# Rotating the keys on VectorE, with ScalarE swapping their halves, in a hybrid decoder block

**Profile.** One profiled execution on the slowest core, in us unless ns is written; L12 is line 12 of the kernel. 1 busy time (PEld: TensorE's weight loads), 2 busy tenths in 40 slices (PEclk: granted clock), 3 DMA queues, 4 the chain that ended last, 5 costly groups with the idle time before them and its releaser, 6 DMA issues.

```text
span 1006.1 us, 9037 instructions; the slowest of 8 cores (996.6 to 1006.1 us)
## 1 busy us (share of the span) xinstructions
PE 824.0 (82%) x3520; PEld 629.0 (63%) x3520; DVE 809.5 (80%) x645; ACT 467.2 (46%) x388; POOL 127.3 (13%) x60
## 2 busy tenths in 40 slices
PE   2387788889988999999999887788977777777677
PEld 1366566677776777878778666556655555544455
DVE  2788889786899688987698598788887777777777
ACT  4222325123323234242221664776766666666664
POOL 0112221600232001430045010000000000000000
PEclk9999999889999999999999997999999999999999
DMA  8999999579989999879999799999999999999992
GB/s 270 308 344 333 344 346 336 205 250 325 330 281 335 346 337 340 299 270 308 352 316 330 252 332 341 347 333 336 347 346 323 348 347 338 336 346 344 326 355 117
DMA packets 45226, 319.93 MB, mean 318 GB/s; under 512 B 4992, under 2 KB 5376, under 8 KB 6656
## 3 DMA queue, kind: packets, MB, share of 16 engines
q1 hardware_dynamic: 44048, 316.69, 92.0%
q10 hardware_dynamic: 1136, 2.67, 1.0%
HBM read 318.82 MB, written 0.52 MB: 317 GB/s over the span
## 4 chain that ended last, share of the span: by engine, by line
issue 40%; PE 30%; DMA 12%; DVE 12%; ACT 2%; POOL 2%; SPq 1%; DVEq 0%; POOLq 0%; ACTq 0%
DMA early_ring<-stream 12%; PE bank L434 7%; DVE early_lo L1004 5%; DVE early_ring L1011 4%; PE bank L425 4%; PE bank L439 3%; PE bank L420 3%; PE bank L421 3%; PE bank L475 3%; ACT early_hi L792 2%; PE bank L532 2%; POOL k_t L1424 1%; PE bank L658 1%; PE bank L706 1%; PE bank L517 1%
## 5 line engine op out<-in xcount | busy, mean ns | idle before, releaser
L1004 DVE TENSOR_TENSOR early_lo<-early_ring,early_hi 128x2048 fp32r<-128x2048 f32 x102 | 238.1, 2339 | 84.9 <-ACT early_hi L792 84.5
L792 ACT ACTIVATE early_hi<-early_ring 128x2048 fp32r<-128x2048 f32 x102 | 195.0, 1913 | 220.6 <-DMA early_ring<-stream 160.1
L1011 DVE CUSTOM_DVE_ANT_0 early_ring<-early_ring,silu_c,vec 128x2048 f32<-128x2048 f32 x96 | 237.5, 2485 | 4.8 <-DMA early_ring<-stream 4.3
L434 PE MATMUL bank<-early_hi,h 128*128 128x512 f32 x512 | 139.2, 416 | 36.3 <-ACT early_hi L792 32.6
L434 PEld LDWEIGHTS bank<-early_hi,h 128*128 128x128 f32 x512 | 99.2, 198 | 65.8 <-ACT early_hi L792 35.5
L420 PE MATMUL bank<-h,early_hi 128*128 128x512 f32 x224 | 95.7, 427 | 4.2 <-ACT v_tok L806 4.2
L1004 DVE TENSOR_TENSOR early_lo<-early_ring,late_hi 128x2048 fp32r<-128x2048 f32 x36 | 81.9, 2287 | 14.6 <-ACT late_hi L792 14.6
L421 PE MATMUL bank<-h,early_hi 128*128 128x512 f32 x224 | 91.9, 410 | 0.0
L1004 DVE TENSOR_TENSOR late_lo<-late_ring,late_hi 128x2048 fp32r<-128x2048 f32 x35 | 79.4, 2286 | 11.5 <-ACT late_hi L792 11.5
L425 PE MATMUL bank<-h,early_lo 128*128 128x512 f32 x256 | 72.6, 406 | 7.0 <-DVE early_lo L1004 6.8
L792 ACT ACTIVATE late_hi<-early_ring 128x2048 fp32r<-128x2048 f32 x36 | 68.0, 1906 | 14.3 <-DMA early_ring<-stream 10.4
(11 more groups left out here) (170 smaller groups left out, 1171.3 us busy)
## 6 DMA issues: line engine op xcount, KB each, us to landing
early_ring<-stream SPq DMA_DIRECT2D x238, 1024.0 KB, 13.8
late_ring<-stream SPq DMA_DIRECT2D x46, 1024.0 KB, 28.0
silu_ring<-stream SPq DMA_DIRECT2D x12, 1024.0 KB, 27.7
x_sb<-x_t SPq DMA_DIRECT2D x4, 1024.0 KB, 16.2
silu_c<-c_row ACTq DMA_DIRECT2D x1, 1024.0 KB, 11.2
rot_sb<-rot ACTq DMA_DIRECT2D x1, 512.0 KB, 17.6
decay_sb<-decay ACTq DMA_DIRECT2D x1, 512.0 KB, 25.2
rot_sb<-rot SPq DMA_DIRECT2D x1, 512.0 KB, 14.5
```

Source lines behind the costliest of these rows:

```text
L434: pe.matmul(banks[tb][:], h[:, k, part + tb * P128:part + (tb + 1) * P128], hi[:, at:at + GW], start=k == 0 and part == H_HI, stop=False)
L792: nc.scalar.activation(w_hi(w), ring(s), ACT.Copy).then_inc(hi_ready, 1)
L1004: nc.vector.tensor_tensor(w_lo(w), ring(s), w_hi(w).bitcast(F32), ALU.subtract).then_inc(lo_ready, 1)
L1011: nc.vector.tensor_tensor_reduce(slot, slot, silu_c[:], 1.0, vec[:, V_B + a:V_B + a + 1], ALU.mult, ALU.add, mod[:, a:a + 1]).then_inc(dot ...
```

**Starting point.**

| | before |
|---|---|
| time, median of 3 runs | 1024.03 us (1020.45 to 1027.01) |
| span of the profiled execution | 1006.1 us |
| TensorE matmul busy | 824.0 us (82%) |
| VectorE busy | 809.5 us (80%) |
| ScalarE busy | 467.2 us (46%) |
| GpSimd busy | 127.3 us (13%), 60 instructions |
| weights' DMA queue | 316.69 MB, 92.0% of the 16 engines' span |

**Computes.**

```python
mod  = silu(c) @ w_ada + b_ada            # shifts, scales and gates
h    = modulate(rms_norm(x, norm1_w), sh1, sc1)
rq, rk, rv, rg, dq, dk, dv = split(h @ w_in)

def rotary(x, rot_dim, base):
    ...
    return concatenate([x1 * cos - x2 * sin, x2 * cos + x1 * sin, x[..., rot_dim:]])

y_ret = retention(rotary(rq), rotary(rk), rv)      # then GroupNorm and silu(rg)
y_dif = diff_attention(rotary(dq), rotary(dk), dv) # then RMSNorm per head
x = x + g1 * (concat(y_ret, y_dif) @ w_out)
x = x + g2 * (square(relu(modulate(rms_norm(x), sh2, sc2) @ w1)) @ w2)
out = rms_norm(x, final_norm_w)
```

**Patch.** ScalarE now copies the key's two halves, swapped, into `turn_b`. VectorE then multiplies `turn_b` by the sine in place, multiplies the key by the cosine, and subtracts (the sine table's sign is that of the other half). GpSimd keeps the small roots and the copies of `h`. In the first group VectorE now rotates key 3 after the remainder of the next chunk.

```diff
+            def swap_key(n, queries=0):
+                act.wait_ge(k_taken, n + 1)
+                if n > 0:
+                    act.wait_ge(k_ready, n)
+                if queries > 0:
+                    act.wait_ge(q_ready, queries)
+                key, lower, upper = k_t[:, n % GH], slice(0, HALF_HD), slice(HALF_HD, HD)
+                nc.scalar.activation(turn_b[lower], key[upper], ACT.Copy)
+                nc.scalar.activation(turn_b[upper], key[lower], ACT.Copy).then_inc(k_swapped, 1)
...
             take_keys(first_end, range(2))
+            swap_key(0)
             round_w("dq0", 3)
             take_keys(first_end, range(2, GH))
             round_w("dk1", 0)
+            swap_key(1)
             round_w("dq1", 0)
...
                         take_strips(d - 1)
+                    if d == 0:
+                        swap_key(2, 1)
                     round_w(*next_kv(unit, j))
+                    if d == 0:
+                        swap_key(3)
...
-            def after_dif_unit(unit, own, group):
+            def after_dif_unit(unit, own, group, queries):
                 for j in range(4):
                     round_w(own, j)
                     if j == 0:
                         take_strips(GH * group + GH - 1)
+                    swap_key(GH * (group + 1) + j, queries.get(j, 0))
                     round_w(*next_kv(unit, j))
...
-            after_dif_unit("dv1", "rq0", 0)
+            after_dif_unit("dv1", "rq0", 0, {0: 1, 1: 2})
...
-            after_dif_unit("rv0", "rg0", 1)
+            after_dif_unit("rv0", "rg0", 1, {1: 3, 2: 4})
...
             for j in range(4):
+                swap_key(GH * 3 + j)
                 round_w(*next_kv("rv1", j))
...
-            def swap_key(n):
+            def rotate_key(n):
                 key = k_t[:, n % GH]
-                dve.wait_ge(k_taken, n + 1)
                 dve.wait_ge(rot_landed, 16 if n < NDIF else 32)
-                if n > 0:
-                    dve.wait_ge(k_ready, n)
-                sin, lower, upper = rot_sb[:, 1], slice(0, HALF_HD), slice(HALF_HD, HD)
-                nc.vector.tensor_tensor(turn_b[lower], key[upper], sin[upper], ALU.mult)
-                nc.vector.tensor_tensor(turn_b[upper], key[lower], sin[lower], ALU.mult).then_inc(k_swapped, 1)
+                dve.wait_ge(k_swapped, n + 1)
+                nc.vector.tensor_tensor(turn_b[:], turn_b[:], rot_sb[:, 1], ALU.mult).then_inc(k_sin, 1)
+                nc.vector.tensor_tensor(key, key, rot_sb[:, 0], ALU.mult).then_inc(k_cos, 1)
+                dve.wait_ge(k_sin, n + 1)
+                dve.wait_ge(k_cos, n + 1)
+                nc.vector.tensor_tensor(key, key, turn_b[:], ALU.subtract).then_inc(k_ready, 1)
...
                         dve.wait_ge(q_ready, 1)
-                        swap_key(2)
+                        rotate_key(2)
                     else:
                         rest_w(own, j)
                     dot(a[0])
-                    if d == 0:
-                        swap_key(3)
                     dot(a[1])
                     rest_w(*next_kv(unit, j))
+                    if d == 0:
+                        rotate_key(3)
                     row_top(d)
...
-            def rotate_key(n):
-                pool.wait_ge(k_swapped, n + 1)
-                key = k_t[:, n % GH]
-                nc.gpsimd.tensor_tensor(key, key, rot_sb[:, 0], ALU.mult).then_inc(k_cos, 1)
-                pool.wait_ge(k_cos, n + 1)
-                nc.gpsimd.tensor_tensor(key, key, turn_b[:], ALU.add).then_inc(k_ready, 1)
```

More of the change, by code:

```diff
@@ L334, in block_kernel @@
         k_taken, v_taken, own_taken = sem("k_taken"), sem("v_taken"), sem("own_taken")
-        k_swapped, k_cos, k_ready = sem("k_swapped"), sem("k_cos"), sem("k_ready")
+        k_swapped, k_sin, k_cos, k_ready = sem("k_swapped"), sem("k_sin"), sem("k_cos"), sem("k_ready")
         own_turned, q_parts, q_sum, q_ready = sem("own_turned"), sem("q_parts"), sem("q_sum"), sem("q_ready")
@@ L1188, in _ @@
             rest_w("dq0", 2)
-            swap_key(0)
+            rotate_key(0)
             rest_w("dq0", 3)
-            swap_key(1)
+            rotate_key(1)
             rest_w("dk1", 0)
@@ L1235, in value_unit @@
                         dve.wait_ge(q_ready, 1)
-                    swap_key(GH * group + j)
+                    rotate_key(GH * group + j)
                     dot(a[1])
@@ L1418, in _ @@
                 nc.gpsimd.tensor_copy(h[:, k, TOK:TOK + OWN], h[:, k, H_COLS - OWN:]).then_inc(own_lo_ready, 1)
-            def rotate_key(n):
-                pool.wait_ge(k_swapped, n + 1)
-                key = k_t[:, n % GH]
-                nc.gpsimd.tensor_tensor(key, key, rot_sb[:, 0], ALU.mult).then_inc(k_cos, 1)
-                pool.wait_ge(k_cos, n + 1)
-                nc.gpsimd.tensor_tensor(key, key, turn_b[:], ALU.add).then_inc(k_ready, 1)
-            for n in range(GH):
-                rotate_key(n)
             for group in range(1, 4):
[L1431 to L1434, removed]
+                root(head_r, head_v, head_v_ready, group, head_r_ready)
             root(head_r, head_v, head_v_ready, 4, head_r_ready)
```

**After the run.** Faster: a run takes 0.51% less time than it did.

| | before | after |
|---|---|---|
| time, median of 20 runs each | 1024.92 us | 1020.63 us |
| ratio after / before | | 0.9949, 95% interval 0.9929 to 0.9969 |
| span of the profiled execution | 1006.1 us | 1016.9 us |
| granted clock of TensorE, cores 0 to 3 / 4 to 7 | 0.955 / 0.957 | 0.918 / 0.946 |

The change is worth 0.5%, about 5 us. So the two traces are compared by stages and by single instructions.

What follows compares the result with a forecast made beforehand. VectorE, TensorE and the weight stream were taken to bound the kernel in turn, VectorE at the first four keys. Adding 11 and 5 us and removing 8 and 19 us nets some 11 us, about 9 arriving: 1015 us, range 1006 to 1025 us.

Steps and rivals of the forecast that it cites:

- the case given the highest chance: Whole kernel: a time within 1% of before, chance 0.50, against 0.42 faster and 0.08 slower by over 1%.
- the point forecast: Whole kernel: 1015 us, with about 9 us of VectorE's saving arriving.
- VectorE sets the pace: First four keys, 196 to 212 us: VectorE busy 13.75 us of 16, TensorE 12.45 us with holes.
- VectorE's sum: All 16 keys: 11 and 5 us added, 8 and 19 us removed, net some 11 us less VectorE.
- The third operation: VectorE, 16 keys: one more operation each, 16 x 0.69 = 11 us added, full-height taking no longer than half-height.
- The end of sharing: VectorE beside GpSimd: about 17 of 32 GpSimd operations collide at 1.14 us, 19 us removed.
- The waits removed: VectorE before three of the first keys: waits of some 2.6 us each go, 8 us removed.
- The waits for ScalarE's swap: Four places where a query's rotation precedes the key: VectorE waits about 2 x 0.6 us each, 5 us added.
- The step that failed: From VectorE to the end: about 9 of 11 us arrive, most in first four keys, rest around next group.
- The forecast's other side: ScalarE's in-order swaps delay weight rounding: 16 x 1.2 us reach TensorE, less 7 us, 1036 us; slower by over 1%: 0.08.

**Why the forecast of 1015 us held in its range, and by what it was too low.**

The measured 1020.63 us lies within the forecast range of 1006 to 1025 us, the direction was right, and the case given the highest chance, a time within 1%, came. But the gain of the point forecast, 9 us, was nearly twice the measured one, about 5 us.

The main cause of the measured outcome is one pause of TensorE. While the first four keys were rotated, TensorE waited for VectorE's remainder of the second `dk1` weight chunk (weights of the second group's keys), 3.5 us in the median of the unedited kernel's cores (2.56 to 6.43 us), and behind the pause the clock was granted at half for some 6 us on the core that was looked at (0.50 from 203 to 209 us), where four matmuls took 2.07 us and not 1.20 us. The remainder was late because key 3's rotation stood in front of it: a wait for GpSimd, and a dot product and a remainder that ran 1.14 and 1.04 us longer beside GpSimd's work. The change takes that away twice, by moving key 3 behind the remainder and by taking GpSimd off the keys, and the stretch between the first and the second group's keys falls from 83 to 79 us. Each part is enough: with the move of key 3 alone, GpSimd still on every key, the kernel took 0.9953 of the time before (0.9924 to 0.9983), and with the first four keys off GpSimd in the old order also 0.9953 (0.9920 to 0.9985). With the first four keys new and the other twelve as before, it took 1020.54 us against 1026.57 us, as much as the full change brings; with only the twelve new, 1026.79 us, none of it.

Point by point:

- That VectorE sets the pace at the first four keys while TensorE has holes was right; it is the stretch that shrank.
- VectorE's sum, a net of 11 us less, came out, but by two misses that cancel, which is luck. The third operation, forecast as 11 us, was right: three operations of 691, 685 and 693 ns on 16 keys are 33.1 us, against 22.0 us before. The end of sharing, forecast as 19 us from one stretched dot product, was right for dot products and remainders (19.5 us from the busy times of their three groups that shrank), but the small operations on the heads' statistics, not in the forecast, lost another 4.0 us (one of them took 1.22 us beside GpSimd and 0.15 us without). The waits removed were 8.0 us, as said, though in other places: 6.6 us before three keys and 1.4 us before a query's rotation. The waits for ScalarE's swap were mis-sized: 9.0 us at seven places, not 5 us at four. Behind the four queries' rotations each took 1.52 us and not 1.2 us; at the three other places, 2.9 us together, the swap stood in ScalarE's queue behind a rounding or a copy out of PSUM. So VectorE's net is 11.1 + 9.0 - 23.5 - 8.0 = 11 us less by the instructions' durations (14 us by the page's busy time, in which overlapping instructions count once: 809.5 to 794.4 us, and 1.0 us more waiting).
- The step that failed is the next, that about 9 of these 11 us would arrive, most at the first four keys and the rest around the next group. Only 4 to 5 us arrived, all of it at the first four keys. There TensorE's one pause and the half clock behind it held the gain. Once the pause was gone, VectorE's further lead brought little: the stretch took 79.0 us with the move of key 3 alone, 78.0 us with the four keys off GpSimd in the old order, and 77.2 us with the full change on the four cores with the higher clock. That TensorE had no room left, being busy 38 of 38 us from 212 to 250 us on five of eight cores already before, would explain why two remedies, each good for the whole, don't add; this reason is argued and not tested. At the next groups nothing arrived: with the twelve later keys new, VectorE saved 19.4 us there, spent 15.5 us on the third operations and the waits for the swap, and waited 6.6 us longer for rounded weights, and the stages took as long as with the old way (303.8 and 316.4 us on the two halves of the chip, against 303.4 and 317.0 us).
- The forecast's other side, ScalarE's swaps holding up the rounding of the next weights for 1036 us, did not come: TensorE's largest group of matmuls on the rounded weights waited 29.3 us for ScalarE in the trace after, against 32.6 us before.

How much sharing costs was shown by itself. When GpSimd worked on an unused tile beside the new way, with no engine losing time to wait for it, the kernel took 1026.55 us against 1026.57 us for the kernel before: all was lost. The Trainium skill says in "SBUF — State Buffer", section "SBUF: two separate sides", that VectorE and GpSimd share one pair of ports, which a VectorE operation with two SBUF inputs and a GpSimd operation that reads SBUF take in turns, each for a whole instruction. The traces agree: beside each other a dot product took 3.49 us (2.35 us alone) and a GpSimd sum 3.19 us (1.3 us alone). In the kernel with the move of key 3 alone VectorE's masking of the scores, one of whose inputs lies in PSUM, took 0.68 us beside a GpSimd product that took 1.29 us, both as long as alone.

What stays open: the full change was not measured on the chip on which its two parts were, so whether it is better by a microsecond or so than either part isn't settled; and a GpSimd that does the later keys without sharing was not tried.

**What to carry to other kernels.**

Find the pause of the engine that bounds the stage, and follow it back by the timeline: here what was saved on the engine in front of it was worth about this pause and the clock lost behind it, 4 to 5 us, though 11 us of work and waits were taken away. In an engine that works in order, move first what the bounding engine waits for ahead of what nobody waits for yet; here one moved line did as much as a division of work among three engines. And when work leaves GpSimd for VectorE to end their sharing, count the new hand-over as well: here the wait for the third engine and the added operation ate 15.5 of the 19.4 us that were saved on twelve of 16 keys, and the rest never reached the end.

**What the runs showed of the hardware that was not expected.**

Full-height and half-height products cost VectorE the same, 0.69 us for 128x512 and 64x512, so what works on half of the partitions twice pays twice. ScalarE's copy is alike: 0.63 us for 64x512 from SBUF, and 0.60 us for 128x512 out of PSUM.

The chip matters more than the change. The kernel before took 1026.57 us on one chip and 1012.33 us on another. In the traces from the second all cores had a granted TensorE clock of 0.95 to 0.97; in those from the first, cores 4 to 7 had 0.90 to 0.92. In the trace of the full change (core 2, TensorE alone: us, busy, granted clock, DMA share, GB/s) the clock goes, without any pause of TensorE, from full speed, 2.4 GHz, to a value that is neither this nor half of it:

```profile
516.00:520.00 4.00, 4.00 (x19) 1.00 1.01 325
520.00:524.00 4.00, 4.00 (x18) 0.88 0.99 308
524.00:528.00 4.00, 4.00 (x17) 0.81 1.03 344
528.00:532.00 4.00, 4.00 (x17) 0.81 0.98 342
```

On the second chip the unedited kernel, as busy there, held full speed (same columns, core 2):

```profile
528.00:532.00 4.00, 4.00 (x19) 1.00 1.01 346
```

On the first chip, in one trace of the kernel with only the first four keys new, the stages from the second group's keys to the last values took 303.4 us on cores 0 to 3 and 317.0 us on cores 4 to 7 (medians). The difference of 13.6 us is almost three times what the change brought. The Trainium skill, "TensorE: Matmul & The Clock Gate", section "Seeing it yourself", tells of a peak-current limiter that takes a whole die to 13/16 of the clock, which is 0.81; the value agrees with these rows, and the die with the mean clocks of that trace (0.91 to 0.92 on cores 0 to 3, 0.94 to 0.95 on cores 4 to 7), though by the second chip's rows the same load need not bring it about.
